# A decoder block on 8 cores: the last slot's own tiles four tiles before the end, head 0 gated and loaded in two parts, and a reordered projection stage

## The edit

- The order of the tiles: 62 and 63 (the last slot's own) come before 58 to 61. K and V are stored when the last tile in this order of a group of four is done. The last eight gate groups follow the last positions directly, two and then six.
- The block means of k are formed in two parts (28 and 4 blocks); head 0's gate products and its selection too (14 and 3 query tiles). Its Q, K and V are loaded in two parts (56 tiles, then 8). The bias tables are loaded earlier and prepared one head at a time.
- The transposes of k are products with an identity of 129 columns, whose last column is ones, into float32 PSUM banks 4 and 5; ScalarE copies that column to a table of sums. Before, the ones were four products of their own into bank 6.
- On VectorE, the hT copies and the scaling of x come before the normalising multiply of the position before.
- At the start, ada_w comes in sixteen halves, the x tiles behind them, and the k and v weights after 9 and 14 of the sixteen sums.
- The gate results of a slot are stored in two halves.

Cut to its core; the semaphores' declarations and renamed waits are left out.

```diff
+        idones = G([130], BF16)
+        ident_bf = idones[:, 0:128]
...
+        ksum = GM([64, 4], F32)
...
+        order = list(range(16)) + [64, 65] + list(range(16, 58)) + [62, 63] + list(range(58, 62))
...
+        RING = (1, 2, 6, 3)
...
+        gates_after = lambda pos: gate_step[pos] if pos < NPOS else gate_tail[0:2] if pos == NPOS else gate_tail[2:]
...
+            for i in range(16):
+                half, kt = i // 8, i % 8
+                e.dma_start(out=adaw[kt][:, half * 1024:(half + 1) * 1024], in_=adaw_v[kt, :, half * 1024:(half + 1) * 1024]).then_inc((adaw2_in if half else adaw_in)[kt], 16)
...
+                if i in (8, 14, 15):
+                    sync_x(e, (8, 14, 15).index(i))
+            for pos in range(3, 7):
...
+                if pos == NPOS - 1:
+                    sync_first_head(e)
+                if pos == NPOS:
+                    e.wait_ge(mm_s, last_grp[NPOS - 1] + 1)
+                    for i, (dst, src) in enumerate(((Tnear, traw_d), (cmask, cmask_d), (rb31, rb31_d))):
+                        e.dma_start(out=dst, in_=src).then_inc(tab_in[2 + i], 16)
+
...
+        def sync_first_head(e):
+            for i in range(2):
+                e.wait_ge(qst_out[i], 64)
+            e.wait_ge(qsth_out, 16)
+            e.dma_start(out=Qaug0[0:64, 0:QT], in_=QS[0]).then_inc(qa_in[0], 16)
+            sync_kmean(e, 0)
+            for i in range(2):
+                e.wait_ge(kst_out[i], 112)
+            e.dma_start(out=Kaug0[0:64, 0:56 * 128], in_=KS[0, :, 0:56 * 128]).then_inc(ka_in[0], 16)
+            for i in range(2):
+                e.wait_ge(vst_out[i], 112)
+            e.wait_ge(hb_s, NPOS)
+            e.dma_start(out=Vld[:, 0:56 * 64], in_=VS[0, :, 0:56 * 64]).then_inc(vld_in, 16)
...
+        def sync_kmean(e, i):
+            b0, b1 = ((0, 28), (28, 32))[i]
+            kmT4 = kmeanT[0:64].rearrange("p (hp two) b -> p hp two b", two=2)
+            e.wait_ge(kmp_s, i + 1)
+            if i:
+                e.wait_ge(gate1_s, 1)
+            e.dma_start(out=kmT4[:, :, 0, b0:b1], in_=kmp[i][0:64]).then_inc(kmt_in, 16)
+            e.dma_start(out=kmT4[:, :, 1, b0:b1], in_=kmp[i][64:128]).then_inc(kmt_in, 16)
...
-                wt = order[pos]
                 for hp in range(4):
-                    e.matmul(psum[:, 6 * 512 + hp * 64 + wt: 6 * 512 + hp * 64 + wt + 1], lhsT=src[:, hp * 128:(hp + 1) * 128], rhs=onesb[:, 0:1],
-                             start=True, stop=True)
-            for hp in range(4):
-                tr = e.transpose(bank16(4)[:, hp * 128:(hp + 1) * 128], src[:, hp * 128:(hp + 1) * 128], ident_bf)
+                    tr = e.matmul(bank(4 + hp // 2, 129, off=hp % 2 * 129), lhsT=src[:, hp * 128:(hp + 1) * 128], rhs=idones[:, 0:129],
+                                  start=True, stop=True)
+            else:
+                for hp in range(4):
+                    tr = e.transpose(bank16(4)[:, hp * 128:(hp + 1) * 128], src[:, hp * 128:(hp + 1) * 128], ident_bf)
...
+            tensor_mod(e, 0)
             tensor_tr_h(e, 0)
-            tensor_mod(e)
+            tensor_mod(e, 1)
...
+                if pos == NPOS:
+                    tensor_gate1_first(e, 0)
+                for sl, gt in gates_after(pos):
+                    if sl == 0 and gt % 4 == 0:
+                        e.wait_ge(Wg_in[gt // 4], 16)
+                    tensor_gates(e, sl, gt)
+                    if (sl, gt) == (7, 10):
+                        tensor_gate1_first(e, 1)
...
-            e.activation(out=Kst[gk_][:, :, tlk * 128:(tlk + 1) * 128], in_=bank16(4, 512).rearrange("p (h t) -> p h t", t=128),
+            kv = psum[:, 4 * 512:6 * 512].rearrange("p (b x) -> p b x", b=2)[:, :, 0:258].rearrange("p b (two t) -> p b two t", t=129)
+            e.copy(ksum[:, wt, :].rearrange("p (b two) -> p b two", two=2), kv[:, :, :, 128])
+            e.activation(out=Kst[gk_][:, :, tlk * 128:(tlk + 1) * 128].rearrange("p (b two) t -> p b two t", two=2), in_=kv[:, :, :, 0:128],
                          func=AF.Copy, scale=gkcol).then_inc(ct_s, 1)
...
+                if pos == order.index(55) + 7:
+                    scalar_kmean(e, 0)
...
-                    for sl, gt in gate_step[pos]:
-                        scalar_gates(e, sl, gt)
+                for sl, gt in gates_after(pos):
+                    scalar_gates(e, sl, gt)
+                    if (sl, gt) == (7, 4):
...
         def vector_projections(e):
             vector_hT(e, 0)
             for pos in range(NPOS + 1):
+                if pos == order.index(55) + 6:
+                    vector_kmean(e, 0)
+                if pos + 1 < NPOS:
+                    vector_hT(e, pos + 1)
+                if pos + 3 < NPOS:
+                    vector_xscale(e, pos + 3)
                 if pos >= 1:
                     if has_q(pos - 1):
                         vector_nmul(e, "q", pos - 1)
                     else:
                         vector_nmul(e, "k", pos - 1)
-                if pos + 1 < NPOS:
-                    vector_hT(e, pos + 1)
-                if pos + 3 < NPOS:
...
+        def vector_kmean(e, i):
+            b0, b1 = ((0, 28), (28, 32))[i]
+            ksv = ksum[:, 2 * b0:2 * b1, :].rearrange("p (b two) h -> p h b two", two=2)
+            e.wait_ge(ct_s, ct_no["k", order.index(55 if i == 0 else 61)] + 1)
+            e.tensor_tensor(out=kms[i], in0=ksv[:, :, :, 0], in1=ksv[:, :, :, 1], op=ALU.add).then_inc(km1_s, 1)
...
         def gpsimd_mod(e):
...
-            for pos in range(4):
+            e.wait_ge(mod0_s, 9)
+            e.dma_start(out=Wkv[:, :, 0:512], in_=win_v[:, :, 512:1024]).then_inc(Wkv_in[0], 16)
+            gpsimd_xrs(e, 0)
+            e.wait_ge(mod0_s, 14)
+            e.dma_start(out=Wkv[:, :, 512:1024], in_=win_v[:, :, 1024:1536]).then_inc(Wkv_in[1], 16)
+            for pos in range(1, 4):
                 gpsimd_xrs(e, pos)
-            e.wait_ge(mod0_s, 8)
+            e.wait_ge(mod0_s, 16)
+            e.wait_ge(ident_s, 1)
+            e.memset(Qaug0[0:64, QT:QP], 0.0).then_inc(qz_s, 1)
+            e.wait_ge(qz_s, 1)
+            e.memset(Qaug0[64:96, :], 0.0).then_inc(qz_s, 1)
+            e.wait_ge(qz_s, 2)
+            e.memset(Mf, 0.0).then_inc(qz_s, 1)
+            e.wait_ge(qz_s, 3)
             e.dma_start(out=Wqp[:, :, 0:512], in_=win_v[:, :, 0:512]).then_inc(Wqp_in[0], 16)
...
         def sync_attention(e):
...
+            sync_kmean(e, 1)
+            sync_gates(e, 7, 0)
+            for i in range(2):
+                e.wait_ge(vst_out[i], 128)
+            e.dma_start(out=Vld[:, 56 * 64:64 * 64], in_=VS[0, :, 56 * 64:64 * 64]).then_inc(vlast_in, 16)
             for i in range(2):
                 e.wait_ge(kst_out[i], 128)
...
-            e.wait_ge(ctmm_s, n_ct)
-            for i, (dst, src) in enumerate(((validb, validb_d), (notown, notown_d), (Tnear, traw_d), (cmask, cmask_d), (rb31, rb31_d))):
-                e.dma_start(out=dst, in_=src).then_inc(tab_in[i], 16)
-            sync_gate_tail(e)
...
+        def tensor_gate1_first(e, i):
+            t0, t1 = ((0, 14), (14, 17))[i]
+            e.wait_ge(kmt_in, 32 * i + 32)
+            if i == 0:
+                e.wait_ge(hT_s, NPOS)
+                e.wait_ge(qa_in[0], 16)
+                e.wait_ge(qz_s, 2)
+            for ti in range(t0, t1):
+                mm = e.matmul(bank(7 * i, 32, off=(ti - t0) * 32), lhsT=Qaug[0][0:96, ti * 128:(ti + 1) * 128], rhs=kmeanT[0:96, 0, :], start=True, stop=True)
+            mm.then_inc(gate1_s, 1)
...
+            e.wait_ge(ct_s, n_ct)
+            for i, zb in enumerate((0, 7, 5)):
+                tensor_gateT(e, 0, "abc"[i], zb)
...
         def vector_attention(e):
...
+            for op in range(8):
+                vector_gate_first(e, 0, op)
+            vector_kmean(e, 1)
+            for op in range(8, 12):
+                vector_gate_first(e, 0, op)
+            for op in range(12):
+                vector_gate_first(e, 1, op)
+            vector_tnear(e, 0)
+            for i in range(3):
+                vector_gate_copy(e, i)
...
                     n_pvslot = vector_fins(e, behind.pop(0), n_pvslot)
+                if p == 22 and h < 7:
+                    vector_tnear(e, h + 1)
```

More of the change, by code:

```diff
@@ L165, in build_nc @@
         TK = Alloc(205, 206)
-        kms = TK([4, 32], F32)
-        kmp = TK([4, 32], BF16)
+        kms = [TK([4, n], F32) for n in (28, 4)]
+        kmp = [TK([4, n], BF16) for n in (28, 4)]
         T2 = Alloc(44.5, 129)
@@ L251, in build_nc @@
         X1S_v = X1S.rearrange("(k p) t -> p k t", p=128)
-        order = list(range(16)) + [64, 65] + list(range(16, 64))
+        order = list(range(16)) + [64, 65] + list(range(16, 58)) + [62, 63] + list(range(58, 62))
         NPOS = len(order)
         own = lambda wt: wt < 64 and wt % 8 >= 6
-        RING = (1, 2, 5, 3)
+        kv_first = [min((wt for wt in range(4 * g, 4 * g + 4)), key=order.index) for g in range(16)]
```

(89 more changed lines are left out.)

166 lines of the change are left out of this document (54 added, 112 removed).

## The program it belongs to

```python
h = RMSNorm(x) * (1 + scale1(c)) + shift1(c)
[q | k | v | p | g_attn | g_pool] = h @ W_in
attn = moba_attention(RMSNorm(q), RMSNorm(k), v, rel_bias)  # 8 heads x 64
    # k_mean = mean of k over each block of 256 keys
    # gate = q @ k_mean, past blocks only; top 3 blocks per query, plus its own
pool = multi-scale causal pooling of p
merged = sigmoid(g_attn) * (attn @ W_ba) + sigmoid(g_pool) * (pool @ W_bp)
x = x + gate1(c) * (merged @ W_out)
h2 = RMSNorm(x) * (1 + scale2(c)) + shift2(c)
x = x + gate2(c) * ((silu(u_g) * u_v) @ W_down),  u = causal depthwise conv3(h2 @ W_up)
```

## The kernel as it stood

| | |
|---|---|
| median of 3 runs | 1851.18 us (1848.64 to 1851.74) |
| the profiled execution | 1853.12 us |
| its span, slowest core (6) | 1851.6 us |
| spans of the cores | 1834.9 to 1851.6 us |
| busy: PE, PEld, DVE, ACT, POOL | 1655.4, 1178.2, 960.8, 1024.4, 602.5 us |

### Profiler output for the unedited kernel

One profiled execution on the slowest core, in us unless ns is written; L12 is line 12 of the kernel. 1 busy time (PEld: TensorE's weight loads), 2 busy tenths in 40 slices (PEclk: granted clock), 3 DMA queues, 4 the chain that ended last, 5 costly groups with the idle time before them and its releaser, 6 DMA issues.

```text
span 1851.6 us, 38049 instructions; the slowest of 8 cores (1834.9 to 1851.6 us)
## 1 busy us (share of the span) xinstructions
PE 1655.4 (89%) x13888; PEld 1178.2 (64%) x13982; DVE 960.8 (52%) x1770; ACT 1024.4 (55%) x1157; POOL 602.5 (33%) x545
## 2 busy tenths in 40 slices
PE   0689889889886799999999999988879999999999
PEld 0445545545554588778777887754447888886444
DVE  3565545545553444544454444234667888886111
ACT  0345445445443498989999899842345555553000
POOL 0344334334333203518448000023223444442000
PEclk9999889999898799999999999999999999999999
DMA  9983444443534503215134022634573544452342
GB/s 248 181 180 105 120 115 121 124 104 106 135 103 94 155 2 115 63 43 143 47 98 120 2 54 56 129 104 116 155 150 41 63 59 52 55 66 61 111 114 91
DMA packets 163757, 185.21 MB, mean 100 GB/s; under 512 B 64180, under 2 KB 126132, under 8 KB 160824
## 3 DMA queue, kind: packets, MB, share of 16 engines
q1 hardware_dynamic: 104088, 152.75, 29.4%
q0 software_dynamic: 59488, 30.02, 13.3%
HBM read 168.59 MB, written 44.14 MB: 115 GB/s over the span
## 4 chain that ended last, share of the span: by engine, by line
PE 61%; DVE 14%; POOL 7%; issue 7%; DMA 6%; ACT 4%; SPq 1%; DVEq 0%; POOLq 0%; ACTq 0%
PE psum L1610 16%; PE psum L944 13%; PE psum L980 12%; PE psum L1645 8%; POOL arena L726 6%; DVE arena L647 6%; DMA SGS<-arena 3%; PE psum L1345 2%; DVE arena L655 2%; ACT arena L1053 2%; DMA arena<-ada_w 2%; DVE arena L633 2%; PE psum L1386 2%; PE psum L431 2%; PE psum L1388 1%
## 5 line engine op out<-in xcount | busy, mean ns | idle before, releaser
L1053 ACT ACTIVATE arena<-psum 128x1536 bf16<-128x1536 f32 (+1 forms) x392 | 528.2, 1434 | 52.2 <-PE psum L944 20.4
L944 PE MATMUL psum<-arena 96*128 96x256 bf16 (+1 forms) x2304 | 313.7, 272 | 11.8 <-ACT arena L1053 9.4
L1610 PE MATMUL psum<-arena 128*128 128x258 bf16 x2816 | 313.9, 274 | 8.3 <-ACT arena L1407 5.2
L980 PE MATMUL psum<-arena 128*128 128x256 bf16 (+1 forms) x2304 | 314.9, 272 | 4.0 <-issue 2.7
L441 PE MATMUL psum<-arena 128*128 128x512 bf16 x1250 | 297.3, 386 | 18.8 <-DVE arena L647 8.6
L1610 PEld LDWEIGHTS psum<-arena 128*128 128x128 bf16 x2816 | 275.9, 98 | 45.6 <-issue 8.6
L944 PEld LDWEIGHTS psum<-arena 96*128 96x128 bf16 x2304 | 203.3, 97 | 85.5 <-issue 52.3
L980 PEld LDWEIGHTS psum<-arena 128*128 128x128 bf16 x2304 | 221.1, 98 | 34.3 <-issue 6.3
L441 PEld LDWEIGHTS psum<-arena 128*128 128x128 bf16 x1312 | 126.2, 99 | 165.4 <-issue 37.4
L1656 ACT ACTIVATE arena<-psum,arena 128x512 f32<-128x512 f32 x176 | 136.3, 776 | 142.3 <-PE psum L1610 142.2
L1103 DVE RECIPROCAL arena<-psum 64x256 f32<-64x256 f32 (+1 forms) x72 | 114.4, 1588 | 86.3 <-PE psum L980 85.5
(11 more groups left out here) (138 smaller groups left out, 1676.0 us busy)
## 6 DMA issues: line engine op xcount, KB each, us to landing
arena<-xw SPq DMA_DIRECT2D x64, 512.0 KB, 4.3
arena<-ada_w SPq DMA_DIRECT2D x32, 512.0 KB, 3.9
arena<-wup POOLq DMA_DIRECT2D x44, 256.0 KB, 5.2
arena<-ada_w SPq DMA_DIRECT2D x8, 1024.0 KB, 24.3
arena<-w_in POOLq DMA_DIRECT2D x8, 1024.0 KB, 44.5
VS<-arena SPq DMA_DIRECT2D x16, 512.0 KB, 5.5
KS<-arena SPq DMA_DIRECT2D x16, 512.0 KB, 5.3
SGS<-arena SPq DMA_DIRECT2D x8, 1024.0 KB, 9.8
```

Of the source, the lines that this page charges most:

```text
L944: mm = e.matmul(bank(3 * sp + i, nq, off=o), lhsT=Kaug[hb_][0:96, kt * 128:(kt + 1) * 128], rhs=Qaug[hb_][0:96, s * 256 + q0:s * 256 + q0 ...
L980: mm = e.matmul(bank(out_bank(slot), nq, off=q0), lhsT=Vaug[hb_][:, 2 * n + ktl, :], rhs=pf[:, 512 * i + o:512 * i + o + nq], start=first ...
L1053: e.activation(out=pf[:, lo:n], in_=psum[:, sp * 1536 + lo:sp * 1536 + n], func=AF.Exp).then_inc(ex_s, 1)
L1610: mm = e.matmul(bank(step_pair[j] * 2 + i, 258), lhsT=W[:, k, which * 128:(which + 1) * 128], rhs=h2T[:, k, 2 * st_ + i, :], start=k == 0, ...
```

## Timing with the edit

Run time went up by 4.2%.

The kernel became slower: it took 1928.6 and 1929.16 us against 1851 us before, a ratio of 1.0422 with a 95% interval of 1.04 to 1.0443. Two more executions (2044.25 and 2060.56 us) had cores at a lower clock, as some executions of every kernel here do, and such executions are left out of all that follows; the plain median of all four is 1986.7 us.

What follows compares the result with a forecast made beforehand. The prediction took VectorE and GpSimd to set the projections' 6.28 us period, with TensorE the limit after the change. Savings of 24 + 24 + 8 = 56 us take 1851 to 1795; it predicted 1796 us, range 1778 to 1818.

Steps and rivals of the forecast that it cites:

- the body of the projections: Projection stage over 64 tiles: less wait and TensorE work, about 35 us at best, taken as 24 us for the clock.
- the transition: From last k/v products to first scores, 48 us: work made ready earlier or done under the gates leaves about 24, saving 24.
- the start: First projection product at about 56 instead of 64.1 us, with weights behind half of ada_w and x later: 8 us saved.
- so TensorE becomes the limit: Projections: hT copies and x scaling ahead of the multiply cover VectorE's 2.32 us wait for GpSimd with their 2.85 us.
- a lower clock from a denser TensorE: Projections: granted clock was 0.94 to 0.95 and a denser TensorE may get less, so 24 us instead of about 35.
- The k transposes: Projections: a 129th column replaces four one-column products per key tile, 0.24 us and their loads; 0.25 us of work a tile.
- The strongest way to the other side: Projections: k chain through two PSUM banks, two ScalarE reads and later release adds 1 us a tile, 1856 us; slower 0.03.
- 0.3 to 0.4 us of wait: Projections: TensorE waits 0.37 us for a freed bank; 0.3 us a tile counted as saved over 64 tiles.
- such a return from x: Start: the 8 us gained is perhaps partly returned in waits for x; no size given.

## Looking back

### Why the prediction was wrong

I forecast 1796 us, a gain of 56: 24 in the body of the projections, 24 in the transition, 8 at the start. The kernel took 1929 us.

**The main cause is the order on VectorE.** In the change the hT copies and the scaling of x stand ahead of the normalising multiply. With the old order put back alone, the changed kernel took 1790 us instead of 1929; with the new order alone, the old kernel took 1955 instead of 1851. The multiply is what frees the PSUM bank of the last position's k (TensorE writes its sums to banks of PSUM, and the groups of products of this stage go round four of them). With a gate group a position makes three groups (k, v, gates), so this position's v product needs the bank of the last position's k, while without a gate group k and v need banks of two positions back: there, in the first positions, the new order ran free of this wait, at 4.16 us a position against 6.2 to 6.3 before. In the changed order, transposes of h, hT copies (2.1 us), scaling (0.74) and multiply (0.68) follow one another before v can start, and k fills only 1.9 us of it: TensorE waited 1.97 us for the multiply, 104 us in 54 places between 120 and 660 us. Moving the multiply ahead of the scaling alone cut the wait to 1.30 us and the time to 1840 us; putting the gates ahead of k, which leaves VectorE as it is and makes v need the bank later, cut it to 0.23 us and the time to 1801 us.

**The step that failed** was that the 2.32 us for which VectorE waits on GpSimd would be covered by the 2.85 us of copies and scaling, "so TensorE becomes the limit". The first half was right: the wait for GpSimd's power fell from 70 places to 14. The second was not: TensorE stood 1.97 us of each gated position of 8.00 us, where a position had taken 6.28. The forecast looked at VectorE's own sum and never asked when TensorE needs the result of the multiply that was put back. The 0.37 us for which TensorE waited on that multiply before the change was the sign that its bank was already used to the last moment, and the change put it behind 2.85 us of other work.

**The clock added two thirds to the idle time.** With these waits the granted clock in the body was 0.90; with the old order in the same kernel, 0.99. The same products took 498.0 and 442.9 us, so of the 137.6 us that the order cost in the body, 82.6 are idle time and 55.0 go with the clock. I had feared a lower clock from a denser TensorE; it fell from a less dense one. The Trainium skill says in "TensorE: Matmul & The Clock Gate", section "A second HAM failure mode: psum-queue depth-cycling", that a TensorE which pauses between groups of products that go round the PSUM banks can fall back and forth between its two clock levels. The trace agrees: 1.00 from 309.0 to 316.5 us, 0.52 from 321.0 to 324.5 us behind a pause of 1.96 us, though not behind each one: within the first of these stretches lies a pause of 1.97 us.

**The k transposes brought nothing.** I counted 0.25 us of TensorE's work a tile, some 16 us. Alone in the old kernel they measured a ratio of 0.9997 (0.9983 to 1.0012). The term was too large, since TensorE's busy time in the body fell by only 3.3 us, and VectorE's period of 6.3 us, which set the pace there, did not move. The strongest way to the other side that I named, that these transposes make each position longer, did not happen either: the right sign would have come from the wrong part.

**A term was missing.** The prediction took one position for the whole stage, and that position's 0.3 to 0.4 us of wait for all of TensorE's slack; but TensorE was idle 62 us of the old body. The change also stores a slot's gate results in two halves. In the old kernel ScalarE stood up to 10.6 us once a slot for the whole store, 41.7 us in four places, and TensorE behind it, 32.6 us in five. With the store halved alone, the old kernel took 1813.6 to 1830.7 us, its body 42.3 us less. The sum had nothing for it.

**The transition** gained 18.7 us instead of 24: 47.9 to 29.2. Among the last gates TensorE stood 8.23 us for the load of the second part of the block means. Its two issues (675.58 and 676.24 us) wait for the means themselves, which VectorE forms behind eight steps of the first selection, and stand behind the bias tables in the same queue; they took about 9 us to land, those of the first part 1.9. No run separates the two causes.

**The start** gained 12.7 us at the first k product instead of 8, and gave 5.87 back at once, inside the body, waiting for the v weights, which are now loaded after 14 of the 16 sums. I had expected such a return from x.

The sum, from the profiled executions: start -12.7, body +95.7 (order about +138, halved store about -42), transition -18.7, rest +11.5, together +75.8 of span. The split of the body holds for the order added to a kernel whose store is halved already; added to the old kernel by itself the order cost 103.5 us of body, since the longer positions absorbed part of the wait for the store. The rest, to which I gave nothing, from the first scores to the end, took 1228 to 1234 us in the four kernels with the whole change and 1221 to 1224 in the four without. TensorE is busy 7.5 us less in the first 600 us of attention (573.7 against 581.2), and its waits there for ScalarE grew from 9.4 to 16.4 us in all; which part of the change makes it so was not isolated, and stays open.

### What to carry to other kernels

Before an instruction is moved back on its engine, look for who waits for its result, not for what its engine idles on: a ring of n buffers gives slack by groups, and the number of groups in a step sets which step's buffer is needed. Count the ring once for each kind of step. Here the new order gained about 2 us in a position without gates and lost 1.7 in one with them; an order chosen by kind of position was not run. A wait that ends last for an engine with a small number (0.37 us) is a warning, and a short pause repeated in each step can cost time a second time in the clock: here 55.0 us on top of 82.6.

A wait that stands only once every eight steps hides in a mean and is missing from any one step: list the period step by step.

### What the runs showed of the hardware that was not expected

- TensorE's mean granted clock in the body went with how it paused: 0.90 with pauses of 1.97 us in nearly each gated position (behind single ones of them 0.52, 0.72 and also 1.00), 0.99 with pauses of 1.30 us, 0.99 to 1.00 with pauses of 0.2 to 0.4 us, 0.95 in the old kernel with one of about 7 us in each slot. At the two levels eight products of 512 columns take 3.39 and 1.89 us.
- The store of a slot's gate results held its buffer for 10.8 us from its issue (395.18 us) to ScalarE's next step (406.02). In halves, each half is written again only with the fifth gate group after its own last, and no wait for it was left in the trace (0 us against 41.7).
- A product with an identity of 129 columns gives transpose and column sum at once: four took 0.39 us, where four one-column products (0.24 us) and four transposes (0.38 us), which overlap in the rows and end 0.48 us after their start, stood before. Over the body that was 3.3 us of TensorE's time, and nothing of the kernel's.
